# Token part of the second sequence placed inside the first sequence's down-projection, which runs from its last block to its first over a blocked activation tile

**Profile.** How to read it: one execution, slowest core, us unless ns; L and a number is a source line. 1 busy time by engine, 2 the same in 40 slices (tenths; PEclk the granted TensorE clock), 3 DMA queues, 4 the chain that set the end, 5 groups by cost and what they waited for, 6 DMA issues and landing times.

```text
span 2092.4 us, 26986 instructions; the slowest of 8 cores (2085.8 to 2092.4 us)
## 1 busy us (share of the span) xinstructions
PE 1873.9 (90%) x9056; PEld 824.7 (39%) x9056; DVE 1421.4 (68%) x1309; ACT 1284.2 (61%) x1367; POOL 388.8 (19%) x574
## 2 busy tenths in 40 slices
PE   3676689999899999999976676999999999999998
PEld 1322233333444444444443223333344444444443
DVE  2769855555878898853356997455569798888322
ACT  3599889999354444421156997999974544444111
POOL 3600260000311111110054004400022111111000
PEclk9877679999999999999998776999999999999999
DMA  8300120000845556529361001200038456554433
GB/s 229 44 1 0 29 43 1 1 1 1 235 130 55 57 59 61 56 45 231 119 172 23 0 1 31 41 1 1 1 69 255 64 58 61 57 56 47 117 109 101
DMA packets 132886, 139.10 MB, mean 66 GB/s; under 512 B 95760, under 2 KB 102544, under 8 KB 132752
## 3 DMA queue, kind: packets, MB, share of 16 engines
q0 software_dynamic: 107648, 47.07, 21.1%
q1 hardware_dynamic: 25104, 90.31, 13.9%
HBM read 148.76 MB, written 33.55 MB: 87 GB/s over the span
## 4 chain that ended last, share of the span: by engine, by line
PE 74%; ACT 9%; issue 7%; DVE 4%; POOL 3%; DMA 2%; DVEq 0%; ACTq 0%; POOLq 0%
PE ps L574 29%; PE ps L589 15%; PE ps L516 11%; PE ps L528 11%; DMA w_in_f<-w_in 2%; DVE h1t L1040 2%; PE ps L441 1%; PE ps L448 1%; ACT ra L741 1%; ACT ra L754 1%; ACT a L753 1%; PE ps L465 1%; ACT a L760 1%; PE ps L494 1%; PE ps L417 1%
## 5 line engine op out<-in xcount | busy, mean ns | idle before, releaser
L574 PE MATMUL ps<-hnT,wupb 128*128 128x512 bf16 x2816 | 608.8, 379 | 2.7 <-ACT hnT L799 2.7
L789 ACT ACTIVATE PT<-ps 128x1536 bf16<-128x1536 f32 x342 | 460.9, 1549 | 5.4 <-PE ps L516 4.1
L574 PEld LDWEIGHTS ps<-hnT,wupb 128*128 128x128 bf16 x2816 | 275.2, 98 | 333.8 <-issue 3.0
L808 ACT ACTIVATE acc<-ps,CST 128x1024 f32<-128x1024 f32 x176 | 211.3, 1201 | 268.8 <-PE ps L574 268.8
L1022 DVE RECIPROCAL rden<-ps 64x512 f32<-64x512 f32 x64 | 215.0, 3359 | 213.6 <-PE ps L528 213.6
L516 PE MATMUL ps<-QT,KT 96*128 96x512 bf16 x1024 | 280.8, 383 | 4.4 <-ACT KT L782 3.2
L528 PE MATMUL ps<-PT,VA 128*128 128x512 bf16 x1024 | 280.5, 382 | 0.0
L1062 DVE SCALAR_TENSOR_TENSOR acc<-ps,CST,acc 128x1023 f32<-128x1023 f32 (+1 forms) x176 | 225.3, 1280 | 51.5 <-ACT acc L808 46.9
L1066 DVE SCALAR_TENSOR_TENSOR acc<-ps,CST,acc 128x1023 f32<-128x1023 f32 (+1 forms) x176 | 225.9, 1283 | 19.4 <-DVE acc L1062 1.4
L822 ACT ACTIVATE ysq<-yo 128x1024 bf16<-128x1024 f32 x32 | 33.8, 1057 | 268.2 <-DVE yo L1086 268.2
L1297 POOL DMA_DIRECT2D wupb<-w_up x88 | 78.1, 894 | 467.0 <-PE ps L574 418.7
(11 more groups left out here) (134 smaller groups left out, 2292.6 us busy)
## 6 DMA issues: line engine op xcount, KB each, us to landing
wupb<-w_up POOLq DMA_DIRECT2D x88, 256.0 KB, 8.1
xt<-x SPq DMA_DIRECT2D x32, 512.0 KB, 10.8
xr<-x SPq DMA_DIRECT2D x32, 512.0 KB, 6.8
out<-h1t SPq DMA_DIRECT2D x32, 512.0 KB, 4.6
hr<-out SPq DMA_DIRECT2D x32, 512.0 KB, 5.3
out<-yo SPq DMA_DIRECT2D x32, 512.0 KB, 3.9
wdbA<-w_down POOLq DMA_DIRECT2D x22, 256.0 KB, 9.0
wdbB<-w_down POOLq DMA_DIRECT2D x18, 256.0 KB, 9.0
```

The lines of the kernel that those rows point to most:

```text
L574: i = e.matmul(bank(part * 4 + t), wupb[j % 2][:, k, part * 128:(part + 1) * 128], hnT[:, k, t * 512:(t + 1) * 512], start=k == 0, stop=k ...
L789: e.activation(out=PT[u % 3][:, 0:n, :], in_=PS[:, 3 * (u % 2):3 * (u % 2) + n, :], func=AF.Exp).then_inc(*EXPD.tick(s, u))
L808: i = e.activation(out=acc[part][:, hf * HT:(hf + 1) * HT].rearrange("p (a b) -> p a b", a=2), in_=PS[:, part * 4 + hf * 2:part * 4 + hf * ...
```

**Old kernel.**

| what | value |
|---|---|
| time, median of 2 runs | 2093.33 us |
| the profiled execution's own time, and the span of its slowest core | 2094.16 us, 2092.4 us |
| TensorE busy, VectorE, ScalarE, GpSimd | 90%, 68%, 61%, 19% |
| stretch 900 to 1010 us: TensorE, VectorE, ScalarE busy; granted clock | 110.00, 40.75, 16.91 us; 1.00 |
| stretch 1060 to 1110 us: the same | 36.35, 33.55, 38.95 us; 0.93 |
| stretch 1110 to 1200 us: the same | 59.02, 69.05, 70.97 us; 0.75 |
| mean granted clock of a core over the span | 0.936 to 0.953 |

**Task.**

```python
proj = rms_norm(x, ln_mix_g) @ w_in          # 1440 columns: u 512, g 512, q_lat 256, kv_lat 128, k_rope 32
xc = depthwise_conv(lru_x, ...)              # u columns
y_lru = gelu(lru_g) * (rg_lru(xc, forward) + rg_lru(xc, reverse))
c_q, c_kv = rms_norm(q_lat), rms_norm(kv_lat)
q, k, v = c_q @ w_uq, c_kv @ w_ukv, ...      # rope on 32 columns
y_mla = attention(q, k, v)
h = x + concat(rms_norm(y_lru), rms_norm(y_mla)) @ w_o
u = depthwise_conv(rms_norm(h) @ w_up)       # 2 x 2816 columns
h = h + (silu(u[:2816]) * u[2816:]) @ w_down
out = rms_norm(h, final_norm_g)
```

**Modification.** The loop over blocks of the down-projection runs from block 15 to block 0 (step k handles block 15 - k), and actT is laid out by blocks, each block's part in one piece. From step 4 on only one pair of banks (2 and 3) is used, and after each half block every engine runs a token slot of the next sequence: 24 slots, of which slots 4 to 19 hold the 16 token blocks and the first four and the last four hold the start and the end of the chain. The next sequence has its own smaller set of buffers (3 for x, 4 for the normed x, one of four blocks for the latents). Two of the four first u groups run in the slots 21 and 22, the other two after the down-projection. The w_in columns of u and g are loaded from slot 20 on, the first 128 of them by themselves. The diff is cut to these parts; `token_slot` appears once for each of TensorE, ScalarE, VectorE and GpSimd.

```diff
-    xnT = sb("xnT", R + 58368, BF16, [8, T])
+    xnT = sb("xnT", R + 36352, BF16, [NTILE, 8, 512])
...
+    XT_AT = ((0, 4096, 8192, 12288, 112640, 91136, 95232, 99328), (152064, 90112, 173056))
+    XN_AT = (tuple(120832 + 2048 * i for i in range(8)), tuple(69120 + 2048 * i for i in range(4)))
+    CLAT_AT = (tuple(137216 + 768 * i for i in range(4)), (120832, 121600, 177152, 84736))
+    LSQ_AT = (tuple(141568 + 768 * i for i in range(4)), (122368,))
+    LAT_AT = ((176640, 77312), (77312,))
...
-    actT = sb("actT", R, BF16, [NJ, T])
+    actT = sb("actT", R, BF16, [NB, NJ, 128])
...
+    def xtok(n):
+        return NTILE - 1 - n // 4, slice(n % 4 * 128, n % 4 * 128 + 128)
+
+
+
+    SLOT0 = 4
+
+    def lat_of(s, n):
+        return lat[s][n // 4 % 2 if s == 0 else 0]
...
+                for k in range(NB):
+                    if k + 1 < NB:
+                        load_hr(k + 1)
+                    if k == 2 and s + 1 < NSEQ:
                         load_bc_mix(s + 1)
                         for n in range(3):
                             load_x(s + 1, n)
-                    if blk == NB - 2 and s + 1 < NSEQ:
-                        for n in range(3, 8):
-                            load_x(s + 1, n)
-                    e.wait_ge(*YND.at(s, blk))
-                    e.dma_start(out=out[s, tk(blk), :], in_=yo[blk % 2][:, :]).then_inc(*YO[blk % 2].tick(s, blk))
+                    if k >= 4 and s + 1 < NSEQ:
+                        for slot in range(2 * k - 8, 2 * k - 6):
+                            if SLOT0 - 2 <= slot and slot + 5 - SLOT0 < NB:
+                                load_x(s + 1, slot + 5 - SLOT0)
+                    e.wait_ge(*YND.at(s, k))
+                    e.dma_start(out=out[s, tk(NB - 1 - k), :], in_=yo[k % 2][:, :]).then_inc(*YO[k % 2].tick(s, k))
...
+                    if s > 0 and t >= 2:
+                        e.wait_ge(*YAD.at(s - 1, NB - 1, t - 2))
...
+            def down_mm(s, k, n, first, last):
+                pair = k if k < 4 else 1
                 for j in range(first, last):
                     tile, row = (wdbA, j) if j < NJA else (wdbB, j - NJA) if j < NJB else (wdbC, j - NJB)
                     w = tile[:, row, n * 512:(n + 1) * 512]
-                    i = e.matmul(bank(2 * (blk % 4) + n), actT[:, j, tk(blk)], w, start=j == 0, stop=j == NJ - 1)
+                    i = e.matmul(bank(2 * pair + n), actT[:, NB - 1 - k, j, :], w, start=j == 0, stop=j == NJ - 1)
                 if last == NJ:
-                    i.then_inc(*DNM.tick(s, blk, n))
-
-            e.wait_ge(*SETV.at("ident"))
-            for s in range(NSEQ):
-                if s > 0:
-                    e.wait_ge(*YAD.at(s - 1, NB - 1, 1))
-                x_transpose(s, 0)
-                x_transpose(s, 1)
-                for n in range(NB):
+                    i.then_inc(*DNM.tick(s, k, n))
+
+            def token_slot(s, slot):
+                n = slot - SLOT0
+                if n == -1:
+                    x_transpose(s, 0)
+                    x_transpose(s, 1)
+                if 0 <= n < NB:
                     token_mm(s, n)
                     if n + 2 < NB:
                         x_transpose(s, n + 2)
-                    if n % 4 == 2:
-                        u_mm(s, 0, n // 4)
                     if n >= 5 and n % 2 == 1:
                         lat_transpose(s, (n - 5) // 2)
-                lat_transpose(s, 6)
-                lat_transpose(s, 7)
+                if n == NB + 1:
+                    lat_transpose(s, 6)
+                    u_mm(s, 0, 0)
+                if n == NB + 2:
+                    lat_transpose(s, 7)
+                    u_mm(s, 0, 1)
+
+            e.wait_ge(*SETV.at("ident"))
+            for s in range(NSEQ):
+                if s == 0:
+                    x_transpose(s, 0)
+                    x_transpose(s, 1)
+                    for n in range(NB):
...
-                for blk in range(4, NB):
-                    e.wait_ge(*YAD.at(s, blk - 4, 1))
+                for k in range(4, NB):
                     for n in range(2):
-                        down_mm(s, blk, n, 0, NJ)
+                        e.wait_ge(*YAD.at(s, 1 if k == 4 else k - 1, n))
+                        down_mm(s, k, n, 0, NJ)
+                        if s + 1 < NSEQ:
+                            token_slot(s + 1, 2 * (k - 4) + n)
...
+            def token_slot(s, slot):
+                n = slot - SLOT0
+                if n == -4:
+                    x_square(s, 0)
+                    x_square(s, 1)
+                if n == -3:
+                    x_square(s, 2)
+                if n == -2:
+                    x_square(s, 3)
+                if n == -1:
+                    x_evacuate(s, 1)
+                if 0 <= n < NB:
+                    token_evacuate(s, n)
+                    if n % 2 == 1 and n + 2 < NB:
+                        x_evacuate(s, n + 2)
+                    if n + 4 < NB:
+                        x_square(s, n + 4)
+                    if n >= 1:
+                        lat_square(s, n - 1)
+                if n == NB:
+                    lat_square(s, NB - 1)
+                if n == NB + 2:
+                    lru_tap2(s, 0, 0)
...
+                for k in range(NB):
+                    if k >= 4 and s + 1 < NSEQ:
+                        token_slot(s + 1, 2 * k - 8)
+                    y_square(s, k)
+                    if k >= 4 and s + 1 < NSEQ:
+                        token_slot(s + 1, 2 * k - 7)
...
-                e.tensor_tensor(out=actT[:, j, :], in0=sgl[:, :], in1=acc[1][:, :], op=ALU.mult).then_inc(*ACTD.tick(s, j))
+                e.tensor_tensor(out=actT[:, :, j, :], in0=sgl[:, :].rearrange("p (b t) -> p b t", b=NB),
+                                in1=acc[1][:, :].rearrange("p (b t) -> p b t", b=NB), op=ALU.mult).then_inc(*ACTD.tick(s, j))
...
+            def y_add(s, k, n):
+                bk = 2 * (k if k < 4 else 1)
+                if n == 0:
+                    e.wait_ge(*HRD[k % 2].at(s, k))
+                    if k >= 2:
+                        e.wait_ge(*YO[k % 2].at(s, k - 2))
+                cols = slice(n * 512, (n + 1) * 512)
+                e.wait_ge(*DNM.at(s, k, n))
+                e.tensor_tensor(out=yo[k % 2][:, cols], in0=bank(bk + n), in1=hr[k % 2][:, cols], op=ALU.add).then_inc(*YAD.tick(s, k, n))
+
+            def y_normalize(s, k):
+                yb = yo[k % 2]
+                e.wait_ge(*YRS.at(s, k))
+                e.scalar_tensor_tensor(out=yb[:, :], in0=yb[:, :], scalar=H1R[:, k:k + 1], in1=BC[:, :], op0=ALU.mult, op1=ALU.mult).then_inc(*YND.tick(s, k))
...
+            def token_slot(s, slot):
+                n = slot - SLOT0
+                if n == -3:
+                    x_normalize(s, 0)
+                if n == -2:
+                    x_normalize(s, 1)
+                    x_normalize(s, 2)
+                if n == -1:
+                    x_evacuate(s, 0)
+                if 0 <= n < NB:
+                    if n >= 6 and n % 2 == 0:
+                        lat_evacuate(s, (n - 6) // 2)
+                    if n >= 4 and n % 2 == 0:
+                        lat_normalize(s, (n - 4) // 2)
+                    if n + 3 < NB:
+                        x_normalize(s, n + 3)
+                    if n % 2 == 0 and n + 2 < NB:
+                        x_evacuate(s, n + 2)
+                if n == NB:
+                    lat_evacuate(s, 5)
+                    lat_normalize(s, 6)
+                if n == NB + 1:
+                    lat_normalize(s, 7)
+                    lat_evacuate(s, 6)
+                if n == NB + 2:
+                    lat_evacuate(s, 7)
+                    lru_tap(s, 0, 0, 0)
+                if n == NB + 3:
+                    lru_tap(s, 0, 0, 1)
+                    lru_tap(s, 0, 0, 2)
...
+                else:
+                    for n in range(3):
+                        lru_tap(s, 0, 1, n)
+                    lru_cast(s, 0, 0)
+                    lru_cast(s, 0, 1)
...
+                for k in range(NB):
+                    y_add(s, k, 0)
+                    if k >= 4 and s + 1 < NSEQ:
+                        token_slot(s + 1, 2 * k - 8)
+                    y_add(s, k, 1)
+                    if k >= 4 and s + 1 < NSEQ:
+                        token_slot(s + 1, 2 * k - 7)
+                    y_normalize(s, k)
...
+            def load_w_in_next(s):
+                e.wait_ge(*DNM.at(s - 1, 13, 1))
+                e.dma_start(out=w_in_f[:, :, 0:128], in_=w_in_v[:, :, 0:128]).then_inc(*WU0.tick(s))
+                for c in range(0, 8, 4):
+                    e.dma_start(out=w_in_f[:, c:c + 4, 512:1024], in_=w_in_v[:, c:c + 4, 512:1024]).then_inc(*WIN[2].tick(s, c) if c < 4 else WIN[2].tick(s))
+                for c in range(0, 8, 4):
+                    e.dma_start(out=w_in_f[:, c:c + 4, 128:512], in_=w_in_v[:, c:c + 4, 128:512]).then_inc(*WIN[1].tick(s, c) if c < 4 else WIN[1].tick(s))
...
```

(240 more changed lines are left out.)

151 lines of the change are left out of this document (60 added, 91 removed).

**Outcome.** The kernel now needs 0.73% less time.

The changed kernel takes 0.9927 of the time before (95% interval 0.9906 to 0.9949). On the median before, 2093.94 us over ten executions, that is 2078.7 us, 15 us less. Slow executions, in which the cores of a die show a lower granted clock, are left out of every ratio. The profiled execution took 2076.18 us, and its slowest core (core 1) spans 2074.4 us.

The account below looks back on a forecast made before the run. TensorE was taken to bound the first down-projection, and latency the 73.4 us after it. Moved work 44, u-weight stall 3.5 and tail 10.5 make 58 us in place of 73.4, gaining 15: 2078 us, range 2066 to 2090.

Parts of the forecast that it names:

- TensorE pays in full for what is moved: In the first down-projection, between half blocks of 22 matmuls (4.75 us), TensorE is the limit, so moved work costs its full time.
- the other engines have time to spare: During the first down-projection VectorE, ScalarE and GpSimd have about 14 us per block and need less than 10.
- The feared way to a slower time: Token slots: five in-order queues lock step, TensorE waits 1.5 us in each of 16; with slower activation write, about 2102 us.
- The size of the moved work: Between the down-projection's half blocks: 16 x 2.2 + 8 x 0.6 + 2 x 1.75 = 44 us.
- The single pair of banks: In the down-projection, using a single pair of banks was taken as free.
- The u weights: First u weights, asked for around the end of half block 14,0, land after 8.1 us, wanted after 5.4: stall about 3.5 us.
- The tail: After the last down matmul, two u groups, the ScalarE tap, three 1.28 us taps and casts before the first gate: 10.5 us.
- The sum: At the seam, 44 + 3.5 + 10.5 = 58 us in place of 73.4, a gain of 15 us.
- The strided write of the activation: The strided activation write was taken as free.

**Why the prediction came out right, and where two of its terms missed.**

**The main cause.** The gain of 15 us is the latency of the second sequence's token part, hidden behind the first sequence's down-projection. Before, 73.8 us passed on the slowest core, with TensorE busy for 47.34 us, from the last down matmul to the first gate matmul; after, 10.7 us. In exchange the down-projection grew from 151.7 to 199.3 us on the slowest core, by 47.6 us: 73.8 - 10.7 - 47.6 = 15.5 us, against 15.2 us measured as time (0.9927 of 2093.94 us). With the token slots and most x loads put back behind the down-projection and all else as changed, the kernel took 1.010 of the time before (interval 1.0075 to 1.0126), so the rest of the change does not bring the gain.

**TensorE pays in full for what is moved: right.** The prediction said that TensorE is the limit in the slots and that the other engines have time to spare. On the slowest core, from 964.10 to 1070.00 us, TensorE was busy for the whole 105.90 us at a granted clock of 1.00, VectorE for 55.22 and ScalarE for 46.78. With 7 of the 8 products of each token group left out, a slot with its half block took 5.37 us in place of 6.60, which is just the products, and TensorE was still without a gap there. The feared way to a slower time, five queues in lock step with 1.5 us of waiting in each of 16 slots, did not occur: between 960 and 1075 us, the stretch of the token slots, TensorE has no wait on any core.

**The size of the moved work: too large.** What is moved between the half blocks was put at 44 us (43.5 before rounding): 1.40 us for a token group, 0.8 for the transposes of a block, 0.6 for a pair of latent blocks, 1.75 for a u group. The trace has 1.41, 0.45, 0.45 and, where no wait or slow clock falls into it, 1.73 to 1.78. So it is 16 x 1.86 + 8 x 0.45 + 2 x 1.75 = 36.9 us. The core with the fewest waits confirms it: its down-projection grew by 188.8 - 151.7 = 37.1. Most of the miss is the transposes, 16 x 0.35 = 5.6 of the 7 us: the 1.03 us that eight of them took as an isolated group were shortened too little. In the slots they cost by their columns: 0.216 us for 512 is 0.054 for 128, and eight of them are 0.43 us, against the 0.45 us of the trace.

**The single pair of banks: taken as free, and not free.** The prediction put its cost at nothing and gave no working for that. From step 4 on, each step of the down-projection sums in the same two banks, so a step may start only when the one before has been added up. The stored h of step 4 was asked for behind 2 MB of other loads on the same queue and landed 10.47 us later on the slowest core (median 5.0). TensorE stood still for 4.6 us there (0.2 to 5.4 by core), and the matmuls behind the wait ran at a granted clock of 0.62: 7.6 us in all. With the first x loads asked for two steps earlier the wait was gone on all eight cores and the kernel took 0.9886 of the time before (0.9861 to 0.9911, which overlaps the change's 0.9906 to 0.9949); with two pairs of banks and the loads as late as ever it was gone too, and the kernel took 0.9879 (0.9860 to 0.9897, clear of it). That the load landed late because it stood in line fits two numbers: between 935 and 970 us the core's DMA engines were busy for 79% of the time, and with the x loads moved VectorE did not wait for it on that core. The Trainium skill, "DMA: Bandwidth & Descriptors", section "Queues, rings and completion order", has the descriptors of one issuing queue consumed in ring order on each DMA engine; the h that lands late behind the x blocks agrees with that.

**The u weights: right in kind and size for the slow cores.** A stall of 3.5 us was forecast, though the two figures given for it, 8.1 us to land and 5.4 us until TensorE wants them, leave 2.7. The trace of the slowest core has 3.1 us: the load was asked for at 1082.55 us, took 7.54 us, and TensorE was ready for it at 1087.24, 4.7 us after it was asked for. The other cores waited for none to 2.8 us.

**The tail: right.** 10.5 us was forecast for what is left between the last down matmul and the first gate matmul; it is 10.7 or 10.8 us on every core.

**The sum.** On the slowest core 36.9 + 7.6 + 3.1 + 10.7 = 58.3 us, where the prediction had 44 + 3.5 + 10.5 = 58. That the total was met to this degree is luck: a term that was 7 us too large covered a wait of 7.6 us that was not foreseen. With that wait taken away by a second pair of banks the kernel took 2068.6 us (0.9879 of 2093.94), 9.4 us under the 2078 forecast. The strided write of the activation was indeed free: it takes 2292 ns, 2293 before.

**What to carry to other kernels.**

Moving a latency chain into a stage where one engine is full costs that engine the whole of the moved work, so price it by back-to-back rates (columns times the rate of the stage's own matmuls), not by groups that stood alone. Before giving PSUM banks away in such a stage, look at what waits the surplus banks were absorbing: with four pairs, VectorE's waits for loads (25.0 us in all, the longest 8.4) never reached TensorE; with one pair, a single wait of 5.9 us cost it 4.6. Keep a bulk prefetch (here 2 MB) out of the queue in front of a load (here 512 KB) that a tight loop is about to need, and look at the next load in line when one wait is gone: with the x loads moved earlier, TensorE waited for the u weights on three cores that had not waited before.

**What the runs showed of the hardware that was not expected.**

A wait of 4.6 us in a stream of matmuls cost more than itself. In the 7.6 us behind it on core 1 of the changed kernel the granted clock was 0.62, and at first weight loads began every 0.43 us in place of 0.216, which is the 1.2 GHz level of the two:

```profile
956.86 0.15 PEld L617 LDWEIGHTS ps<-wdbA,actT 128*128 128x128 bf16 x1 [0.28 <-issue]
957.28 0.15 PEld L617 LDWEIGHTS ps<-wdbA,actT 128*128 128x128 bf16 x1 [0.28 <-issue]
957.71 0.15 PEld L617 LDWEIGHTS ps<-wdbA,actT 128*128 128x128 bf16 x1 [0.28 <-issue]
```

The Trainium skill, "TensorE: Matmul & The Clock Gate", section "Wait — 56ns, not 53.3ns?", gives 426.7 and 215.7 ns between starts of 512 columns at the two levels; the trace agrees. The fall was not the same on all cores: between 935 and 970 us the mean granted clock was 0.90 on the cores that waited 4.6 and 5.4 us, 0.95 on those that waited 2.1, 3.3 and 4.2 us, and 1.00 on the three that waited 0.2, 1.2 and 2.5 us. The length of the wait alone does not decide it: with the x loads moved earlier, two cores that waited 2.2 and 2.3 us for the u weights had 0.94 and 0.90 from 1085 to 1100 us, and two that waited 2.8 and 3.1 us had 1.00.

Nor did every fall follow a wait. With two pairs of banks, core 2 fell to a granted clock of 0.84 from 954.65 to 960.23 us, between the two levels, right behind 9.65 us in which TensorE had been busy throughout; weight loads began every 0.26 us, and the half block took 5.58 us in place of 4.75. What set this off is not shown.
